# Hybrid decoder step on eight cores: key and query factors written into the exponentials' buffers, cache copies issued behind branch B, squares of six chunks added by GpSimd before TensorE sums them

## The diff under test

Three things change. First, the factor of keys and queries is written into an EXS buffer (`exs.take()`) in place of a tmp buffer. Second, the two cache copies of the second supertile's layers are issued by the sync engine behind branch B of the layer (after the last t2 of its tile 1), not at the layer's start. Third, in layers 1 to 3 the norm's squares of chunks 0-3 and 4-5 go into f32 tmp buffers, GpSimd adds those of a group (three additions and one), the last addition giving a bf16 bt buffer, and TensorE sums four operands per tile where it summed eight; the sum of a group is issued 8 (chunks 0-3), 9 (chunks 4-5), 9 (6) and 10 (7) steps after the start of the tile's output projection. Layer 0's norms stay as they are.

```diff
--- before.py
+++ after.py
@@ -47,6 +47,9 @@
 BIAS_AFTER = {(0, 1): (5,), (1, 1): (3, 7)}
 
 
+GROUPS = [(0, 1, 2, 3), (4, 5), (6,), (7,)]
+
+
 def home(si, t):
 
     return HOME[si][t]
@@ -213,23 +216,35 @@
 
         whole = Item(si=si, l=l, tl=tl)
 
-        squared = [Item(si=si, l=l, tl=tl, c=c) for c in range(NCH)]
+        groups = GROUPS if l > 0 else [(c,) for c in range(NCH)]
+        whole.about["parts"] = len(groups)
+        summed = [Item(si=si, l=l, tl=tl, i=i, parts=len(groups), group=group) for i, group in enumerate(groups)]
 
         def square(c):
+            i = [c in group for group in groups].index(True)
+            group = groups[i]
+            x = Item(si=si, l=l, tl=tl, c=c, alone=len(group) == 1)
+
             def step():
-                x = squared[c]
-                x["sq"] = bts.take()
+                if x["alone"]:
+                    x["sq"] = summed[i]["sq"] = bts.take()
+                else:
+                    x["sq"] = summed[i]["sq%d" % group.index(c)] = tmps.take()
+                    x["sq"].until = ("xa", (si, l, tl.t, i))
                 do("norm_square", x)
+                if not x["alone"] and c == group[-1]:
+                    summed[i]["sq"] = bts.take()
+                    do("norm_add", summed[i])
             return step
 
-        def sums(c):
+        def sums(i):
             def step():
-                if c == 0:
+                x = summed[i]
+                if i == 0:
                     whole["pst"] = psum_att.take()
                     whole["pst"].until = ("xn", (si, l, tl.t, NCH - 1))
-                x = squared[c]
                 x["pst"] = whole["pst"]
-                x["sq"].until = ("sums", (si, l, tl.t, c))
+                x["sq"].until = ("sums", (si, l, tl.t, i))
                 do("norm_sums", x)
             return step
 
@@ -244,7 +259,7 @@
                     x["gates"] = now["gates"]
                 do("norm_apply", x)
             return step
-        return [square(c) for c in range(NCH)], [sums(c) for c in range(NCH)], factor, [apply(c) for c in range(NCH)]
+        return [square(c) for c in range(NCH)], [sums(i) for i in range(len(groups))], factor, [apply(c) for c in range(NCH)]
 
     for k in range(NSLOTS):
         do("fetch", Item(k=k, l=0, pn=PIECES[k][0]))
@@ -305,7 +320,7 @@
                     it["pst"] = psum_score.take()
                     it["pst"].until = ("rs", key)
                     it["sq"].until = ("ps", it["pst"])
-                    it["rs"] = tmps.take()
+                    it["rs"] = exs.take()
                     it["rs"].until = ("qk", key) if not outs else ("kf", (l, outs[-1][1]))
                     do("qk_sums", it)
 
@@ -590,11 +605,13 @@
 
             def follow(sn, ln, tn, squares_at, sums_at, factor_at, products_at):
 
+
                 squares, sums, factor, products = norm_steps(sn, ln, tn)
                 tag = ("xn", tn.t)
                 for c in range(NCH):
                     weave.after(squares_at(c), squares[c], tag)
-                    weave.after(sums_at(c), sums[c], tag)
+                for i in range(len(sums)):
+                    weave.after(sums_at(i), sums[i], tag)
                 weave.after(factor_at, factor, tag)
                 for c in range(NCH):
                     weave.after(products_at + c * 5 // 8, products[c], tag)
@@ -609,7 +626,7 @@
                 if not at_end:
                     for tn in tiles_at(si, l + 1)[0]:
                         if tn.t == tl.t:
-                            follow(si, l + 1, tn, lambda c: c + 1, lambda c: c + 3, NCH + 2, NCH + 3)
+                            follow(si, l + 1, tn, lambda c: c + 1, lambda i: GROUPS[i][-1] + (5 if i == 0 else 4 if i == 1 else 3), NCH + 2, NCH + 3)
                 for ec in range(8):
                     it = Item(si=si, l=l, tl=tl, ec=ec, e4=ec % 4, w=W["o%d" % (ec // 4)])
 
@@ -639,7 +656,7 @@
 
 SIGNALS = ["ps",
                "d_set", "d_wmt", "d_wms", "d_bgh", "a_se",
-               "xsq", "sums", "nr_ln", "nr_rs", "xn",
+               "xsq", "xa", "xs", "sums", "nr_ln", "nr_rs", "xn",
                "sq", "r_ln", "rs", "qk", "kf", "v", "v_out",
                "prev_k", "prev_v", "keep_k", "keep_v",
                "ex", "pt", "ds", "rc", "ya", "th", "t2", "pat", "pa", "pas", "pb", "pc",
@@ -852,12 +869,15 @@
 
             for what, it in steps:
                 if what == "norm_sums":
-                    tl, pst, c = it["tl"], it["pst"], it["c"]
-                    if c == 0:
+                    tl, pst, i, group = it["tl"], it["pst"], it["i"], it["group"]
+                    if i == 0:
                         q.wait_ge(*free(pst))
-                    q.wait_ge(*at("xsq", (it["si"], it["l"], tl.t, c)))
-                    mm = pe.matmul(PSB[pst.index][:, 0:tl.n], ONESB[:], BTS[it["sq"].index][:, 0:tl.n], start=(c == 0), stop=(c == NCH - 1))
-                    mm.then_inc(up("sums", (it["si"], it["l"], tl.t, c)), 1)
+                    if len(group) == 1:
+                        q.wait_ge(*at("xsq", (it["si"], it["l"], tl.t, group[0])))
+                    else:
+                        q.wait_ge(*at("xa", (it["si"], it["l"], tl.t, i)))
+                    mm = pe.matmul(PSB[pst.index][:, 0:tl.n], ONESB[:], BTS[it["sq"].index][:, 0:tl.n], start=(i == 0), stop=(i == it["parts"] - 1))
+                    mm.then_inc(up("sums", (it["si"], it["l"], tl.t, i)), 1)
 
                 elif what == "qk_proj":
                     tl, g, ps = it["tl"], it["g"], it["ps"]
@@ -1052,12 +1072,13 @@
                     else:
                         q.wait_ge(*at("res", (si, l - 1, tl.t, c)))
                     q.wait_ge(*free(it["sq"]))
-                    act.activation(BTS[it["sq"].index][:, 0:tl.n], x_of(si, tl, c), AF.Square).then_inc(up("xsq", (si, l, tl.t, c)), 1)
+                    sq = BTS[it["sq"].index] if it["alone"] else TMPS[it["sq"].index]
+                    act.activation(sq[:, 0:tl.n], x_of(si, tl, c), AF.Square).then_inc(up("xsq", (si, l, tl.t, c)), 1)
 
                 elif what == "norm_factor":
                     si, l, tl, pst = it["si"], it["l"], it["tl"], it["pst"]
                     sums = PSB[pst.index][:, 0:tl.n]
-                    q.wait_ge(*at("sums", (si, l, tl.t, NCH - 1)))
+                    q.wait_ge(*at("sums", (si, l, tl.t, it["parts"] - 1)))
                     act.activation(sums, sums, AF.Ln, bias=EPSC[:, 0:1], scale=1.0 / D).then_inc(up("nr_ln", (si, l, tl.t)), 1)
                     q.wait_ge(*at("nr_ln", (si, l, tl.t)))
                     act.activation(sums, sums, AF.Exp, scale=-0.5).then_inc(up("nr_rs", (si, l, tl.t)), 1)
@@ -1082,7 +1103,7 @@
                     act.activation(sums, sums, AF.Ln, bias=EPSC[:, 0:1], scale=1.0 / 64).then_inc(up("r_ln", key), 1)
                     q.wait_ge(*free(it["rs"]))
                     q.wait_ge(*at("r_ln", key))
-                    act.activation(TMPS[it["rs"].index][:, 0:tl.n], sums, AF.Exp, scale=-0.5).then_inc(up("rs", key), 1)
+                    act.activation(EXS[it["rs"].index][:, 0:tl.n], sums, AF.Exp, scale=-0.5).then_inc(up("rs", key), 1)
 
                 elif what == "v_proj":
                     tl, ps = it["tl"], it["ps"]
@@ -1194,7 +1215,7 @@
 
                 elif what == "qk_apply":
                     si, l, tl, g = it["si"], it["l"], it["tl"], it["g"]
-                    ps, rs = PSB[it["ps"].index], TMPS[it["rs"].index]
+                    ps, rs = PSB[it["ps"].index], EXS[it["rs"].index]
                     q.wait_ge(*at("constq", "all"))
                     q.wait_ge(*at("rs", (si, l, tl.t, g)))
                     if g == "k":
@@ -1415,6 +1436,20 @@
                     q.wait_ge(*free(it["cv"]))
                     pool.dma_start(out=CV, in_=cv_d[l].rearrange("n j f -> j n f")).then_inc(up("cv", l, 16), 16)
 
+                elif what == "norm_add":
+                    si, l, tl, i, group = it["si"], it["l"], it["tl"], it["i"], it["group"]
+                    sq = [TMPS[it["sq%d" % k].index][:, 0:tl.n] for k in range(len(group))]
+                    for k in range(2, len(group), 2):
+                        q.wait_ge(*at("xsq", (si, l, tl.t, group[k - 1])))
+                        pool.tensor_tensor(sq[k - 2], sq[k - 2], sq[k - 1], op=ALU.add).then_inc(up("xs", (si, l, tl.t, i, k - 2)), 1)
+                        q.wait_ge(*at("xsq", (si, l, tl.t, group[k + 1])))
+                        pool.tensor_tensor(sq[k], sq[k], sq[k + 1], op=ALU.add).then_inc(up("xs", (si, l, tl.t, i, k)), 1)
+                        q.wait_ge(*at("xs", (si, l, tl.t, i, k)))
+                    q.wait_ge(*at("xsq", (si, l, tl.t, group[-1])))
+                    q.wait_ge(*free(it["sq"]))
+                    pool.tensor_tensor(BTS[it["sq"].index][:, 0:tl.n], sq[0], sq[len(group) // 2], op=ALU.add).then_inc(
+                        up("xa", (si, l, tl.t, i)), 1)
+
                 elif what == "att_scores":
```

(9 more changed lines are left out.)

## What the kernel has to compute

```python
def _rmsnorm(x, w):
    xf = x.astype(jnp.float32)
    r = lax.rsqrt(jnp.mean(xf * xf, axis=-1, keepdims=True) + EPS)
    return (xf * r).astype(x.dtype) * w
...
def _mixer_inputs(x, p):
    xn = _rmsnorm(x, p["norm_w"])
    h = jnp.einsum("btd,de->bte", xn, p["w_in"])
    q, k, v, z_a, gate_b, gate_c, h_b, z_b, u, v_c, z_c, g = _split_cols(h)
    q = _rmsnorm(q.reshape(n, t, N_KV_HEADS, Q_GROUP, HEAD_DIM), p["q_norm_w"])
    k = _rmsnorm(k.reshape(n, t, N_KV_HEADS, HEAD_DIM), p["k_norm_w"])
    ...
def _merge(x, y_a, y_b, y_c, z_a, z_b, z_c, gates, p):
    a = jnp.einsum("bte,ed->btd", jax.nn.silu(z_a) * y_a, p["w_out_a"])
    b = jnp.einsum("bte,ed->btd", jax.nn.silu(z_b) * y_b, p["w_out_b"])
    c = jnp.einsum("bte,ed->btd", jax.nn.silu(z_c) * y_c, p["w_out_c"])
    m = gates[:, :, 0] * a + gates[:, :, 1] * b + gates[:, :, 2] * c
    return x + jnp.einsum("btd,de->bte", m, p["w_o"])
...
    for l in range(DEPTH):
        q, k, v, z_a, gate_b, conv_in, z_b, u, v_c, z_c, gates = _mixer_inputs(yp, p)
        y_a = _attn_prompt(q, k, v, sinks[l])
        ...
        yp = _merge(yp, y_a, gate_b * conv_out, y_c, z_a, z_b, z_c, gates, p)
        q, k, v, z_a, gate_b, conv_in, z_b, u, v_c, z_c, gates = _mixer_inputs(ys, p)
        y_a, new_k, new_v = _attn_sample(q, k, v, cache_k[l], cache_v[l], sinks[l])
        ...
        sk.append(new_k)
        sv.append(new_v)
```

## The kernel as it stood

| what | value |
|---|---|
| time, median of 3 runs | 2996.83 us (2995.58 to 3003.17) |
| profiled execution: its own time / span of the slowest core | 2997.65 us / 2996.0 us |
| spans of cores 0 to 7 | 2994.8, 2974.9, 2973.9, 2988.8, 2991.3, 2974.0, 2996.0, 2974.6 us |
| TensorE busy (slowest core) | 2886.6 us, 96% |
| VectorE, ScalarE, GpSimd busy | 43%, 39%, 41% |
| DMA queue of GpSimd (weights) / of the sync engine | 49.7% / 4.8% of 16 engines' span |
| sum matmuls of the norm (L859) | 192 |
| squares of the norm (L1055, ScalarE) | 192, mean 546 ns at 384 columns and others |
| GpSimd's f32 operation of two tensors (page) | mean 1049 ns for 128x384 and others (L1486), 1269 ns for 128x512 (L1428) |
| cache copies | 8 of 960 KB |

### Its profile

One profiled execution on the slowest core, in us unless ns is written; L12 is line 12 of the kernel. 1 busy time (PEld: TensorE's weight loads), 2 busy tenths in 40 slices (PEclk: granted clock), 3 DMA queues, 4 the chain that ended last, 5 costly groups with the idle time before them and its releaser, 6 DMA issues.

```text
span 2996.0 us, 56159 instructions; the slowest of 8 cores (2973.9 to 2996.0 us)
## 1 busy us (share of the span) xinstructions
PE 2886.6 (96%) x18308; PEld 1574.8 (53%) x18308; DVE 1302.5 (43%) x2691; ACT 1154.8 (39%) x2198; POOL 1227.6 (41%) x1298
## 2 busy tenths in 40 slices
PE   7999999998799999999999999999999999999999
PEld 3566576655355555555555555455545555554554
DVE  4524535343353255245325523552454246425533
ACT  5325335342442253235325422532352254225321
POOL 3532543434173335326432642443264317333542
PEclk9999999999899999999999999999999999999999
DMA  9655656889936446444644545744444453535442
GB/s 186 109 97 97 110 105 114 149 153 169 190 64 124 78 82 121 83 74 77 123 79 78 107 82 122 159 94 78 85 82 96 83 103 64 107 69 99 82 90 67
DMA packets 72568, 309.54 MB, mean 103 GB/s; under 512 B 17120, under 2 KB 31456, under 8 KB 42976
## 3 DMA queue, kind: packets, MB, share of 16 engines
q0 software_dynamic: 45024, 263.34, 49.7%
q1 hardware_dynamic: 27264, 42.61, 4.8%
HBM read 557.96 MB, written 19.15 MB: 193 GB/s over the span
## 4 chain that ended last, share of the span: by engine, by line
PE 88%; DVE 3%; issue 3%; DMA 2%; ACT 2%; POOL 1%; DVEq 0%; SPq 0%; ACTq 0%; POOLq 0%
PE ps L848 52%; PE ps L1018 13%; PE ps L1031 8%; PE ps L986 4%; PE ps L949 4%; DMA yp<-tmp 2%; PE ps L908 1%; PE ps L939 1%; PE ps L859 1%; PE ps L884 1%; DVE xnT L1192 1%; POOL bt L1428 1%; DVE tmp L1178 1%; PE ps L997 1%; PE ps L932 1%
## 5 line engine op out<-in xcount | busy, mean ns | idle before, releaser
L848 PE MATMUL ps<-xnT,ring 128*128 128x384 bf16 (+5 forms) x9888 | 1890.0, 338 | 40.0 <-DVE MBR L1344 14.7
L848 PEld LDWEIGHTS ps<-xnT,ring 128*128 128x128 bf16 x9888 | 927.4, 98 | 819.2 <-issue 116.4
L1352 DVE SCALAR_TENSOR_TENSOR tmp<-tmp,ps 128x384 f32<-128x384 f32 (+3 forms) x552 | 321.5, 583 | 839.5 <-ACT tmp L1160 572.5
L1160 ACT ACTIVATE tmp<-ps,BGH 128x384 f32<-128x384 f32 (+3 forms) x552 | 333.6, 604 | 827.4 <-PE ps L848 816.0
L1428 POOL TENSOR_TENSOR bt<-PA,home 128x512 bf16<-128x512 f32 x296 | 368.5, 1269 | 99.8 <-ACT PA L1103 99.0
L1486 POOL TENSOR_TENSOR tmp<-tmp 128x384 f32<-128x384 f32 (+3 forms) x184 | 193.0, 1049 | 523.7 <-DVE tmp L1352 523.6
L1379 POOL DMA_DIRECT2D ring<-wp x240 | 135.7, 566 | 605.9 <-PE ps L1031 231.4
L1031 PE MATMUL ps<-MBR,ring 128*128 128x384 bf16 (+3 forms) x1472 | 277.9, 338 | 2.7 <-POOL MBR L1486 2.7
L1486 POOL TENSOR_TENSOR MBR<-tmp 128x384 bf16<-128x384 f32 (+3 forms) x184 | 194.0, 1054 | 199.9 <-DVE tmp L1352 197.9
L1045 ACT ACTIVATE tmp<-ps 128x384 f32<-128x384 f32 (+3 forms) x200 | 99.3, 497 | 341.4 <-PE ps L848 338.9
L1031 PEld LDWEIGHTS ps<-MBR,ring 128*128 128x128 bf16 x1472 | 141.4, 98 | 117.6 <-issue 4.1
(11 more groups left out here) (108 smaller groups left out, 2369.1 us busy)
## 6 DMA issues: line engine op xcount, KB each, us to landing
ring<-wp POOLq DMA_DIRECT2D x132, 1024.0 KB, 8.7
ring<-wp POOLq DMA_DIRECT2D x96, 1152.0 KB, 9.0
ring<-wp POOLq DMA_DIRECT2D x12, 512.0 KB, 5.2
home<-xp SPq DMA_DIRECT2D x32, 192.0 KB, 5.5
yp<-tmp SPq DMA_DIRECT2D x32, 192.0 KB, 5.3
home<-xp SPq DMA_DIRECT2D x16, 256.0 KB, 7.8
home<-biasall SPq DMA_DIRECT2D x4, 1024.0 KB, 25.0
sko<-ck SPq DMA_DIRECT2D x4, 960.0 KB, 8.7
```

What stands on the lines that cost most here:

```text
L848: mm = pe.matmul(out, w[:, k, c0:c0 + nc_], xnT[:, k, cols], start=(k == 0), stop=(k == NCH - 1))
L1160: act.activation(TMPS[tg.index][:, 0:tl.n], PSB[psg.index][:, 0:tl.n], AF.Tanh, bias=BGH[:, bcol:bcol + 1], scale=0.5).then_inc(up("tgh", ...
L1352: dve.scalar_tensor_tensor(tg[:, 0:n], tg[:, 0:n], 1.0, PSB[it["psa"].index][:, 0:n], op0=ALU.add, op1=ALU.mult).then_inc(up("tg", key), 1)
```

## Measured

New time over old: 0.9933, so faster.

The changed kernel takes 2978.51 us by the median of five runs (2975.41 us the lowest); two of the five, at 3398 and 3481 us, ran with a lowered clock on one half of the chip, and the ratio leaves such runs out. It is 0.9933 of the kernel before, with a 95% interval of 0.9915 to 0.9951, which is 20 us of 2996.8 us, or 2976.8 us. The forecast was 2961 us, between 2950 and 2977 us.

A forecast was written before the change was run, and what follows sets the result against it. The prediction took TensorE to bound the kernel almost everywhere. From 2996.8 us it took 21 us for the stall at the turn and 13.7 us for removed matmuls, giving 2962 us; it predicted 2961 us, range 2950 to 2977.

The forecast's parts named there:

- The price of a matmul: TensorE's norm sums, 18 of 24 tiles per layer: eight become four, at 0.181 us (384 columns) and 0.235 us (512), saving 13.7 us.
- the 1 or 2 us more: Faster cores: a possible further gain of 1 or 2 us.
- GpSimd's additions: Output projection, where GpSimd is idle: four additions per tile, 1.0 to 1.27 us each, with no wait expected.
- that the slow four cores would come down to the fast four: Turn from first to second supertile: factors in other buffers and copies off full DMA engines end the stall, about 21 us.
- The way to a slower kernel: Sums wait 1.5 us for GpSimd in 18 tiles (27 us), branch B takes over the stall: 3010 us; slower given 0.03.

## Looking back

### Why the gain came, and why it was half of the forecast

**Main cause of the measured gain.** The change gave 20 us where 36 us were forecast. The main cause is the matmuls taken away. The norm's squares are added by GpSimd first, so TensorE issues 72 sum matmuls fewer (192 to 120). With only this part of the change the kernel took 0.9956 of the time before (0.9939 to 0.9973), 13 us of the 20 us that the whole change gave (0.9933, interval 0.9915 to 0.9951; timed again it was 0.9920). The cores without a stall at the turn from the first supertile to the second say the same: 2973.9 to 2974.9 us before, 2961.8 to 2964.5 us after, 11.0 us in the mean. The rest comes from shorter stalls on the other cores at that turn.

**The price of a matmul was a little too high.** The forecast took 72 matmuls away (from 18 tiles of the 24 that the four layers have together) for 13.7 us, from 0.181 and 0.235 us for a matmul of 384 and 512 columns, as the busy time of all dense projections divided by their number. That average holds the isolated and slowed ones too. In a full stream, as the chain of waits shows it, eight matmuls took 1.30 us at 384 columns and 1.73 us at 512, 0.163 and 0.216 us each, which gives, with 0.8 us for the eight small ones, 40 x 0.163 + 24 x 0.216 + 0.8 = 12.5 us. The faster cores gained 11.0 us; the 1 or 2 us more that the forecast allowed them did not come. Of the missing 1.5 us, 1.1 us is one wait of TensorE for GpSimd's sum.

**GpSimd's additions cost next to nothing.** The forecast expected no wait for them. GpSimd is busy for 75 us more, 1.00 us per addition at 384 columns and 1.27 us at 512. TensorE waited for the last addition once in the whole execution. The trace of the changed kernel, the last addition of a group on the slowest core:

```profile
L1450 POOL TENSOR_TENSOR bt<-tmp x36: 457/1002/1274, 247.2 to 2693.7; 128x384 bf16<-128x384 f32 x20, 128x512 bf16<-128x512 f32 x12, 128x256 bf16<-128x256 f32 x2, 128x128 bf16<-128x128 f32 x2
...
who waited for it (us, times):
  PE ps L879: 1.1, 1
```

**The step that failed: that the slow four cores would come down to the fast four.** The forecast took the whole gap between the two kinds of cores, 21 us, for the price of one stall: the wait for the write of y (the output) out of a buffer that a key or query factor needs. That stall was real, 12.5 us of waits of TensorE and about 5 us by which its matmuls took longer at the lowered clock, 17.7 us between the slowest core and a fast one; the other 3.4 us had arisen before it. The wait for y is gone. What was not asked is which transfer lands next. The masks that multiply the attention's exponentials are loaded into the memory that the old x leaves, by the same queue as y, in the same stretch of full DMA engines. On the slowest core they were issued at 777.4 us and landed 31.9 us later in the kernel before, at 809.3 us, when TensorE was still held by y. In the changed kernel they landed at 811.5 us. GpSimd had then been ready to multiply with them for 13.9 us, and TensorE had waited 6.3 us, with a granted clock of 0.86 from 800 to 825 us. So the gap between slow and fast cores went from 14 to 22 us to 9 to 13 us, not to nothing. With one mask of four loaded, this wait was down to 1.7 us on one core and gone on the others, and seven cores ended between 2962.4 and 2964.9 us. The time was 0.9913 of the kernel before (0.9882 to 0.9944); in the profiled execution the eighth core, which ended last, waited 4.3 us at the next turn, behind the load of the sample tokens. That the measured 2976.8 us still lies below the 2977 us that the forecast gave as its upper end is owed to the width of the range, not to this step.

**The three parts at the turn, told apart.** With the cache copies back at the layer's start the masks landed at 810 to 817 us on the late cores and TensorE waited 8.0 to 13.4 us there, where it waits 6.2 to 7.2 us in the whole change; the time was 0.9941 (0.9920 to 0.9963). With the factors back in the buffers that y uses, and the copies moved, the wait for y returned (13.6 us of ScalarE on one core) and the time was 0.9931 (0.9912 to 0.9951), no different from the whole change: a core pays one wait or the other, and by the times they cost about the same.

These two kernels and the one with the grouped squares alone were timed on one chip, so their runs can be set side by side. The grouped squares alone took 2986.9 to 2991.3 us, with the copies moved as well 2979.5 to 2984.9 us, and with the factors moved in place of the copies 2979.1 to 2989.1 us. So moving the copies gave some 8 us by itself, as much as was left to gain beyond the squares, and no run shows that the factors' new buffers gave anything beyond that. How the copies did it is open: the last y landed hardly sooner on the cores that still waited, but two of the eight cores no longer stalled. The whole change was timed apart from them and can be compared by its ratio alone. The 95% intervals of all these ratios overlap, and with the copies not moved one core lost 9.2 to 10.7 us more at the next turn, so the sizes are rough. The changed kernel without the grouped squares was not run.

**The way to a slower kernel did not come about.** The forecast named one, to 3010 us: a wait of 1.5 us for GpSimd's sum in each of 18 tiles, and branch B, whose first buffers y also holds, taking over the whole stall. There was one such wait of 1.1 us, and ScalarE, which fills branch B's first tmp buffers, waited for no DMA on any core between 740 and 850 us.

**The full DMA engines.** From 740 to 780 us the DMA engines of the changed kernel's slowest core were full (share 1.02) at 172 GB/s written. Of the 6.87 MB moved 6.38 MB are weights, read as f32 and stored as bf16, so the core read about twice as many bytes for them, an estimate of 320 GB/s. The Trainium skill, "HBM Reference", section "Specifications (TRN2)", states that two cores share one memory domain and get about 358 GB/s each when both stream. The estimate from the trace lies a tenth below that figure, so this stretch is near the limit that it sets. The Trainium skill, "DMA: Bandwidth & Descriptors", section "Queues, rings and completion order", states that a DMA engine takes turns between the queues that have work for it. The trace fits that as far as it goes: while the masks were on their way, from 775 to 812 us, GpSimd's queue moved 4.24 MB and the sync engine's 2.74 MB side by side. The 1 MB of masks, issued behind seven of the eight writes of y on the same queue, took 36.6 us, and 1 MB pieces of weights on the other 13.7 us in the median. What share of the turns each had, no run shows.

### What to carry to other kernels

Before taking a stall's whole length as the gain of removing its cause, list every transfer issued in the same stretch with its landing time, and compare each with the moment at which its reader would then be ready: here the masks landed at 809 us before the change, and in the changed kernel their reader was ready at 798 us. In a stretch where the DMA engines are full, try first to take transfers out of it: here moving the cache copies away gave some 8 us by itself in the runs on one chip, while another buffer for the factor only uncovered the next wait. Take the price of a removed matmul from a run of matmuls without a gap, not from the mean busy time of the group. And compare a slow core with a fast one at the same matmul before and behind a stall: only what the gap grows by there is the stall's.

### What the runs showed of the hardware

One core of each neighbouring pair is late and the other is not. In the changed kernel's profile cores 0, 2, 5 and 7 end at 2973.0 to 2975.0 us and cores 1, 3, 4 and 6 at 2961.8 to 2964.5 us; in another execution it is 0, 2, 4 and 6 (2970.9 to 2971.7 us), and in the kernel before it was 0, 3, 4 and 6. In these three executions every pair (0, 1), (2, 3), (4, 5), (6, 7) has one of each. The same 1 MB of masks took 36.6 us on core 7 and 20.7 us on core 3, the early one of its pair:

```profile
L1573 SPq DMA_DIRECT2D home<-biasall x1: 434/434/434, 769.0 to 769.0; - x1
...
DMA to landing us min/median/max: 20.7/20.7/20.7
```

In each pair of the changed kernel the early core had issued its masks 2.4 to 4.6 us ahead of the late one. That this head start is the reason was not tested. With the grouped squares alone all eight cores waited in the profiled execution, and with the copies back at the layer's start cores 6 and 7 both did, so the pattern is common and not certain.

In this case an idle time of TensorE cost more than itself. In the kernel before, the stretch from 800 to 825 us, with most of the 12.5 us of waits in it, had a mean granted clock of 0.67 (0.50, the lower of its two levels, from 810 to 820 us), and its matmuls took about 5 us longer than the same ones at 1.00. In the changed kernel, with 6.3 us of waits, it was 0.86 and about 2 us. Both are estimates from the lengths of the matmul groups. The lowered clock also covers time in which TensorE stood idle, so (1 - 0.67) x 25 = 8.3 us would be too much.
